# An encoder layer on eight cores: the first k step of keys/values and of both query groups put ahead of the second

**Profile.** One profiled execution on the slowest core, in us unless ns is written; L12 is line 12 of the kernel. 1 busy time (PEld: TensorE's weight loads), 2 busy tenths in 40 slices (PEclk: granted clock), 3 DMA queues, 4 the chain that ended last, 5 costly groups with the idle time before them and its releaser, 6 DMA issues.

```text
span 142.9 us, 2339 instructions; the slowest of 8 cores (141.0 to 142.9 us)
## 1 busy us (share of the span) xinstructions
PE 135.2 (95%) x783; PEld 117.1 (82%) x783; DVE 113.6 (80%) x265; ACT 101.0 (71%) x216; POOL 37.8 (26%) x39
## 2 busy tenths in 40 slices
PE   6829999999999899999999999999999999999992
PEld 6708888888888899987887899999998888888881
DVE  0335899687898989968888899997999978599553
ACT  4327665787979699977999599975979649956000
POOL 1000000009384640660110225238200272800000
PEclk9995999999999999999999999999999999999999
DMA  4999999999999745341267047491004440400034
GB/s 122 169 261 337 337 315 324 335 267 385 247 307 349 275 169 180 116 147 38 114 174 266 0 149 190 165 321 64 5 0 147 147 147 0 147 0 5 0 116 178
DMA packets 8586, 25.06 MB, mean 175 GB/s; under 512 B 1216, under 2 KB 1984, under 8 KB 8576
## 3 DMA queue, kind: packets, MB, share of 16 engines
q1 hardware_dynamic: 8576, 24.93, 55.2%
HBM read 23.87 MB, written 1.05 MB: 174 GB/s over the span
## 4 chain that ended last, share of the span: by engine, by line
PE 85%; DMA 5%; DVE 4%; ACT 3%; SPq 1%; issue 1%; DVEq 0%; ACTq 0%
PE acc L1144 20%; PE acc L1126 15%; PE acc L1099 15%; PE acc L1111 8%; PE sc L983 6%; PE turn L999 6%; DMA raw<-in_w 5%; PE turn L1111 4%; PE acc L1170 3%; PE turn L1010 3%; PE sc L993 1%; PE turn L1020 1%; PE sc L1156 1%; DVE x_tok L963 1%; DVE w_split L709 1%; ACT w_split L546 1%
## 5 line engine op out<-in xcount | busy, mean ns | idle before, releaser
L709 DVE TENSOR_TENSOR w_split<-raw,w_split 128x1024 fp32r<-128x1024 f32 x34 | 41.2, 1219 | 4.6 <-ACT w_split L546 4.5
L546 ACT ACTIVATE w_split<-raw 128x1024 fp32r<-128x1024 f32 x35 | 36.5, 1054 | 6.8 <-DMA raw<-in_w 6.7
L1144 PE MATMUL acc<-xn,w_split 128*128 128x256 f32 x240 | 33.2, 288 | 0.0
L1144 PEld LDWEIGHTS acc<-xn,w_split 128*128 128x128 f32 x240 | 30.5, 191 | 1.1
L1099 PE MATMUL acc<-w_split,xn 128*128 128x512 f32 x96 | 25.4, 412 | 3.3 <-ACT w_split L610 2.6
L1099 PEld LDWEIGHTS acc<-w_split,xn 128*128 128x128 f32 x96 | 18.3, 198 | 7.5 <-ACT w_split L610 3.1
L517 POOL TENSOR_TENSOR p_score<-p_score,rinv 128x512 f32<-128x512 f32 x12 | 13.4, 1116 | 40.8 <-DVE rinv L797 40.8
L1126 PE MATMUL acc<-w_split,y_split 128*128 128x512 f32 x96 | 24.0, 395 | 0.0
L1126 PEld LDWEIGHTS acc<-w_split,y_split 128*128 128x128 f32 x96 | 17.3, 188 | 3.2
L601 ACT ACTIVATE p_score<-p_score,nmax 128x129 f32<-128x129 f32 (+1 forms) x40 | 16.5, 416 | 1.1 <-DVE nmax L768 1.1
L507 POOL TENSOR_TENSOR ur<-uvar,half 128x8 f32<-128x8 f32 (+1 forms) x8 | 13.0, 1627 | 13.5 <-DVE uvar L854 10.6
(11 more groups left out here) (103 smaller groups left out, 183.1 us busy)
## 6 DMA issues: line engine op xcount, KB each, us to landing
raw<-in_w SPq DMA_DIRECT2D x35, 512.0 KB, 5.4
x_tok<-in_x SPq DMA_DIRECT2D x2, 512.0 KB, 10.6
y<-in_memT SPq DMA_DIRECT2D x4, 256.0 KB, 9.7
gate<-in_mem SPq DMA_DIRECT2D x2, 512.0 KB, 11.5
gate<-in_xT SPq DMA_DIRECT2D x3, 320.0 KB, 8.8
out<-x_tok SPq DMA_DIRECT2D x3, 256.0 KB, 2.3
raw<-in_w SPq DMA_DIRECT2D x2, 256.0 KB, 4.9
u_norm<-in_halo SPq DMA_DIRECT2D x1, 256.0 KB, 10.4
```

Source lines behind the costliest of these rows:

```text
L546: act.activation(ws[:, j % W_RING, 0, :], raw[:, j % RAW_RING, :], ACT.Copy).then_inc(w_hi, 1)
L709: dve.tensor_tensor(ws[:, j % W_RING, 1, :], raw[:, j % RAW_RING, :], ws[:, j % W_RING, 0, :].bitcast(F32), ALU.subtract).then_inc(w_lo, 1)
L1144: last = pe.matmul(bank[:, j * TOK:(j + 1) * TOK], weights(n, b, slice(first_col + j * P, first_col + (j + 1) * P)), x_part(k, a, slice(0, ...
```

**Timings so far.**

| | before |
|---|---|
| median of 3 runs | 144.86 us (144.68 to 146.56) |
| profiled execution, its own time | 145.41 us |
| its span (slowest of 8 cores: 141.0 to 142.9) | 142.9 us |
| PE busy | 135.2 us (95%) |
| DVE busy | 113.6 us (80%) |
| ACT busy | 101.0 us (71%) |
| HBM read | 23.87 MB |

**Task.**

```python
u = rms_norm(x, norm_g[i]) @ w_in[kind][j]
u_mix, u_memq, u_gate = jnp.split(u, [MIXER_IN[kind], MIXER_IN[kind] + MEM_WIDTH], axis=-1)
y_mix = sliding_window_sink_attention(u_mix, a_q_norm_g[j], a_k_norm_g[j], a_sink[j])
y_mem = memory_cross_attention(u_memq, mem_q_norm_g[i], mk, mv)
y = jnp.concatenate([y_mix.astype(x.dtype), y_mem.astype(x.dtype)], axis=-1) * jax.nn.silu(u_gate)
x = x + y @ w_out[i]
```

**Patch.** The first units of KV, Q0 and Q1 (units 0, 4, 8) are now each loaded and split in two halves of one k step (128 x 512). PE runs k 0 of all three, then k 1 of all three, then the units as before; unit 8 thereby comes earlier by six places of ORDER. Q1 uses the loop of KV and Q0, in which each of the three passes runs over both token tiles at once. The load queue issues x 0, the three k 0 halves, x 1, the three k 1 halves, and the four loads of constants (ALiBi table, identity, gains, sinks) after unit 5 of ORDER instead of before unit 3. The slot tables of all engines are replaced by others; of them the diff shows a part.

```diff
--- before.py
+++ after.py
@@ -51,10 +51,11 @@
 P_RING = 4
 
 
-ORDER = ([0, 4, 1, 2, 3, 5, 6, 7] + list(range(8, 12)) + list(range(16, 20)) + list(range(12, 16))
+ORDER = ([0, 4, 8, 1, 2, 3, 5, 6, 7] + list(range(9, 12)) + list(range(16, 20)) + list(range(12, 16))
          + list(range(20, UNITS)))
 PLACE = {u: j for j, u in enumerate(ORDER)}
-STEP_ORDER = [2 * u + i for u in ORDER for i in range(2)]
+SPLIT = 3
+STEP_ORDER = [2 * u + i for i in range(2) for u in ORDER[:SPLIT]] + [2 * u + i for u in ORDER[SPLIT:] for i in range(2)]
 
 EARLY = 5
 X_LOADS = ((0,), (1,), (2, 3), (4, 5), (6, 7))
@@ -65,63 +66,63 @@
...
-KEYS_AT = {41: 0, 45: 1}
-Q_AT = {50: (0, 0), 53: (0, 1), 69: (1, 0), 70: (1, 1)}
-X_HI_AT = {0: 0, 1: 1, 2: 2, 3: 3, 4: 4, 5: 5, 6: 6, 7: 7}
-FIRST_HI_AT = {0: 0, 1: 1}
-ACT_SLOTS = 67
-Z_AT = {42: 0, 45: 1, 63: 2, 66: 3, 72: 4}
-SCORE_AT = {32: 0, 38: 1, 40: 2, 42: 3, 47: 4, 51: 5, 59: 6, 64: 7, 71: 8, 75: 9, 77: 10, 79: 11}
-X_LO_AT = {0: 0, 2: 1, 3: 2, 4: 3, 5: 4, 6: 5, 8: 6, 9: 7}
-FIRST_LO_AT = {0: 0, 1: 1}
-BIAS_AT = {5: 2, 7: 1, 28: 0}
-DVE_SLOTS = 88
+KEYS_AT = {42: 0, 46: 1}
+Q_AT = {51: (0, 0), 54: (0, 1), 72: (1, 0), 73: (1, 1)}
+X_HI_AT = {0: 0, 3: 1, 5: 2, 6: 3, 7: 4, 8: 5, 9: 6, 10: 7}
+FIRST_HI_AT = {0: 0, 1: 1, 2: 2, 3: 3, 4: 4, 5: 5}
+ACT_SLOTS = 69
+Z_AT = {36: 0, 43: 1, 57: 2, 60: 3, 63: 4}
+SCORE_AT = {29: 0, 31: 1, 36: 2, 38: 3, 43: 4, 46: 5, 50: 6, 56: 7, 62: 8, 63: 9, 65: 10, 69: 11}
+X_LO_AT = {0: 0, 3: 1, 5: 2, 6: 3, 7: 4, 8: 5, 9: 6, 11: 7}
+FIRST_LO_AT = {0: 0, 1: 1, 2: 2, 3: 3, 4: 4, 5: 5}
+BIAS_AT = {10: 1, 11: 2, 13: 0}
+DVE_SLOTS = 79
...
@@ -194,12 +195,12 @@
 
 def hi_count(j, half=1):
 
-    return half + 1 if j == 0 else j + 2
+    return SPLIT * half + j + 1 if j < SPLIT else SPLIT + j + 1
 
 
 def lo_count(j, half=1):
 
-    return half + 1 if j == 0 else 2 + sum(v not in POOL_UNITS for v in range(1, j + 1))
+    return SPLIT * half + j + 1 if j < SPLIT else 2 * SPLIT + sum(v not in POOL_UNITS for v in range(SPLIT, j + 1))
 
 
 def win_unit(u):
@@ -299,7 +300,7 @@
 
         const_full = sem("const_full")
         xT_full = [sem(f"xT_full{i}") for i in range(len(X_LOADS))]
-        first_full = [sem(f"first_full{i}") for i in range(2)]
+        first_full = [sem(f"first_full{i}") for i in range(2 * SPLIT)]
         raw_full = [sem(f"raw_full{i}") for i in range(RAW_RING)]
         tok_full = [sem(f"tok_full{i}") for i in range(5)]
         memT_full = [sem(f"memT_full{i}") for i in range(4)]
@@ -386,7 +387,7 @@
 
         def wait_raw(eng, j):
 
-            eng.wait_ge(raw_full[j % RAW_RING], 16 * (j // RAW_RING + (j % RAW_RING > 0)))
+            eng.wait_ge(raw_full[j % RAW_RING], 16 * (j // RAW_RING + (j % RAW_RING >= SPLIT)))
 
         def wait_unit_over(eng, j):
 
@@ -428,8 +429,9 @@
                                  xT[:, first:end]).then_inc(xT_full[i], 16)
 
             def load_half(i):
-                cols = slice(i * 512, (i + 1) * 512)
-                sp.dma_start(raw[:, 0, cols], w[ORDER[0], :, cols]).then_inc(first_full[i], 16)
+                half, j = divmod(i, SPLIT)
+                cols = slice(half * 512, (half + 1) * 512)
+                sp.dma_start(raw[:, j, cols], w[ORDER[j], :, cols]).then_inc(first_full[i], 16)
 
             def load_unit(j):
                 if j >= RAW_RING:
@@ -437,19 +439,19 @@
                 sp.dma_start(raw[:, j % RAW_RING, :], w[ORDER[j]]).then_inc(raw_full[j % RAW_RING], 16)
 
             load_x(0)
-            load_half(0)
+            for i in range(SPLIT):
+                load_half(i)
             load_x(1)
-            load_half(1)
-            load_unit(1)
+            for i in range(SPLIT, 2 * SPLIT):
+                load_half(i)
             load_x(2)
-            load_unit(2)
+            load_unit(3)
             load_x(3)
+            load_unit(4)
+            load_x(4)
+            load_unit(5)
             for dst, src in ((slope_dist[:], alibi), (ident[:], ident_d), (gn[:], gains), (snk[:], sink)):
                 sp.dma_start(dst, src).then_inc(const_full, 16)
-            load_unit(3)
-            load_x(4)
-            load_unit(4)
-            load_unit(5)
             load_unit(6)
             load_unit(7)
             sp.dma_start(x_tok[:, 0, :], x_d[0:P, :]).then_inc(tok_full[0], 16)
@@ -604,10 +606,11 @@
                 if q in X_HI_AT:
                     x_split_hi(X_HI_AT[q])
                 if q in FIRST_HI_AT:
-                    half_unit = FIRST_HI_AT[q]
-                    cols = slice(half_unit * 512, (half_unit + 1) * 512)
-                    act.wait_ge(first_full[half_unit], 16)
-                    act.activation(ws[:, 0, 0, cols], raw[:, 0, cols], ACT.Copy).then_inc(w_hi, 1)
+                    i = FIRST_HI_AT[q]
+                    half, j = divmod(i, SPLIT)
+                    cols = slice(half * 512, (half + 1) * 512)
+                    act.wait_ge(first_full[i], 16)
+                    act.activation(ws[:, j, 0, cols], raw[:, j, cols], ACT.Copy).then_inc(w_hi, 1)
                 if q in HI_AT:
                     unit_hi(HI_AT[q])
                 if q in X_STATS_AT:
@@ -798,10 +801,10 @@
                 if q in X_LO_AT:
                     x_split_lo(X_LO_AT[q])
                 if q in FIRST_LO_AT:
-                    half_unit = FIRST_LO_AT[q]
-                    cols = slice(half_unit * 512, (half_unit + 1) * 512)
-                    dve.wait_ge(w_hi, hi_count(0, half_unit))
-                    dve.tensor_tensor(ws[:, 0, 1, cols], raw[:, 0, cols], ws[:, 0, 0, cols].bitcast(F32),
+                    half, j = divmod(FIRST_LO_AT[q], SPLIT)
+                    cols = slice(half * 512, (half + 1) * 512)
+                    dve.wait_ge(w_hi, hi_count(j, half))
+                    dve.tensor_tensor(ws[:, j, 1, cols], raw[:, j, cols], ws[:, j, 0, cols].bitcast(F32),
                                       ALU.subtract).then_inc(w_lo, 1)
                 if q in BIAS_AT:
                     alibi_bias(BIAS_AT[q])
@@ -1069,9 +1072,9 @@
             for m, n in enumerate(STEP_ORDER[:LAST]):
                 s = slice_of(n)
                 step = n - s
-                place = m // 2
-
-                if s not in (KV, Q0) and n % 2 == 0:
+                place = PLACE[n // 2]
+
+                if s not in (KV, Q0, Q1) and n % 2 == 0:
                     wait_lo(pe, place)
                 if s == MEM:
                     pe.wait_ge(m_lo, step + 1)
@@ -1083,16 +1086,16 @@
                     if q in QK_AT:
                         scores(QK_AT[q])
                     bank = stage_bank[acc_bank(n, t)]
-                    if s in (KV, Q0):
+                    if s in (KV, Q0, Q1):
 
                         for a, b in PASSES if t == 0 else ():
-                            if (a, b) == (0, 0) and (m < 2 or n % 2 == 0):
+                            if (a, b) == (0, 0) and (place < SPLIT or n % 2 == 0):
                                 pe.wait_ge(w_hi, hi_count(place, n % 2))
                             elif (a, b) == (1, 0) and s == KV:
                                 pe.wait_ge(x_lo, k + 1)
-                            elif (a, b) == (0, 1) and (m < 2 or n % 2 == 0):
-                                if place == 0:
-                                    pe.wait_ge(w_lo, lo_count(0, n))
+                            elif (a, b) == (0, 1) and (place < SPLIT or n % 2 == 0):
+                                if place < SPLIT:
+                                    pe.wait_ge(w_lo, lo_count(place, n % 2))
                                 else:
                                     wait_lo(pe, place)
                             for tile in range(2):
@@ -1102,13 +1105,12 @@
                                 if k == KT - 1 and (a, b) == PASSES[-1]:
                                     last.then_inc(acc_done, 1)
                         final = k == KT - 1
-                    elif s in (Q1, MEM):
-                        if k == 0 and s == MEM:
+                    elif s == MEM:
+                        if k == 0:
                             pe.wait_ge(evac_done, EVAC_DONE[Q0, t])
                         for a, b in PASSES:
                             cols = slice(t * P, (t + 1) * P)
-                            tok = ys[:, k, a, cols] if s == MEM else x_part(k, a, cols)
-                            last = pe.matmul(bank[:], tok, weights(n, b, slice(0, 512)),
+                            last = pe.matmul(bank[:], ys[:, k, a, cols], weights(n, b, slice(0, 512)),
                                              start=(k == 0 and (a, b) == PASSES[0]),
                                              stop=(k == KT - 1 and (a, b) == PASSES[-1]))
                         final = k == KT - 1
@@ -1147,7 +1149,7 @@
                                                  start=(k == 0 and j == 0 and (a, b) == PASSES[0]),
                                                  stop=(k == KT - 1 and (a, b) == PASSES[-1]), skip_group_check=True)
                         final = k == KT - 1
```

(81 more changed lines are left out.)

**Outcome.** The kernel now needs 1.4% more time.

| | before | after |
|---|---|---|
| median of 5 runs | 145.29 us | 147.97 us |
| ratio, with 95% interval | | 1.0144 (1.0099 to 1.019) |
| span of a core, mean of all cores | 141.96 us (7 runs) | 143.30 us (3 runs) |
| span of the slowest core, mean of the same runs | 142.90 us | 145.40 us |

The kernel is slower by 1.4%, about 2.1 us; 142.3 us had been forecast. Two of the five runs of after, the profiled one (158.93 us) among them, ran with TensorE's granted clock at about 0.83 on some cores (6 and 7 in the profile): the ratio leaves these two out, and PE's rows are read from cores 0 to 5. The 7 runs of before in the table are a later set than the 3 of after; a third set of 12 gave before 142.39 and 143.40 us, so some 0.4 to 0.5 us of such a difference can lie between sets.

What follows compares the result with a forecast made beforehand. The prediction took PE, busy about 135 of 142.9 us, as the bound, so only its idle or slow time could go. It summed 144.86 - 2.8 + 0.3 = 142.3 us, range 140.6 to 145.0.

Steps and rivals of the forecast that it cites:

- The 3.9 us called removable: Near the start on PE: waits of 2.56 and 0.58 us plus 0.8 us of slow clock could go, 3.9 us in all.
- Up to 16 us PE gets 2.8 us ahead: At the start: two steps of query work between k 0 and k 1 of keys/values regain 2.8 of 3.9 us.
- Of that, 2.5 us last to the end: After the start: full DMA, busy DVE and new slot tables take back only 0.3 us of the 2.8 us.
- Constants out of the early stream make the next units earlier: Early load stream: with the constants gone from it, units 3 to 5 come a little earlier; no size of its own.
- The halves are small loads that come one after another: Early loads: second half split only at 8.78 us before; k 1 of keys/values should now start at about 11 us.
- The new slot tables may open small waits: After the start: the replaced tables may add small waits, counted within the 0.3 us charge.
- The way to the slower side: Middle of the kernel: rearranged slots leave DVE behind PE, waits exceed the gain, end at about 146.5 us; no separate chance.

**Why the prediction was wrong.**

**The main cause: half a megabyte more had to land ahead of keys/values in a stretch where DMA is full.** The kernel takes 1.4% longer instead of 1.8% less. The prediction saw that PE waits for data and gave it 2.8 us of query work to fill the holes. That work needs a unit of its own (0.5 MB) that was loaded behind all of keys/values before. DMA was busy nearly all the time (share 0.92 to 1.00 from 4.3 to 26 us), so what moves ahead delays what stands behind: the second unit of keys/values landed at 15.0 us instead of 12.3, the last of the first queries at 29.6 instead of 24.4. With the early unit's two loads left out and every matmul kept, the first gate step came 1.9 us earlier and the kernel took 1.0005 of the time before instead of 1.0144. This explains why nothing is gained at the first gate step. That the kernel ends later than before comes behind it: about 1 us from the new slot tables, and cores that lie further apart.

**The second cause: the gain was sized on the core that had most to gain.** The 3.9 us called removable (two waits of 3.1 us and a slow clock for 0.8) are those of core 1. Up to 13 us the eight cores of the kernel before waited 1.48 us on the mean, core 5 not at all, and only core 1 had the slow clock. The time is that of the slowest core, and core 5, with no wait to fill, had a span of 142.6 us against core 1's 142.9. So in that execution not more than 0.3 us was to be had as long as core 5 kept its time (an estimate from the two spans).

Point by point:

- *Up to 16 us PE gets 2.8 us ahead.* Right on core 1, wrong as a size for the kernel. There the hole of 2.56 us and the stretch at a mean granted clock of 0.60 are gone, and the first six projection steps end 3.1 us earlier (the same matmuls counted in both kernels). On the mean of the cores they end at 16.68 us instead of 17.50, 0.8 us earlier.
- *Of that, 2.5 us last to the end.* This step failed as well. The prediction named the full DMA, but charged 0.3 us for all that follows. Measured as means of the cores, the lead was 1.34 us at the end of keys/values (which came at 26.74 us, not 25.30, with two query steps more done) and -0.11 us at the first gate step (45.31 against 45.20). On the way PE waited 0.6 to 1.6 us on half of the cores for the last of the six half units, 0.89 and 0.60 us on two for late query units, and 0.72 us on five of six for DVE at the transposes of the keys. These are 1.5 us on the mean, and the kernel before had 0.45 us of waits from 13 us on.
- *Constants out of the early stream make the next units earlier.* Right as far as it goes, and worth nothing: with the constants loaded early again the unit behind them landed 1.5 us later, keys/values ended 1.4 us later, and the first gate step came at the same 45.3 us. The wait only changes its place.
- *The halves are small loads that come one after another.* Seen, but whether small loads cost rate by themselves stays open. From 13 to 20 us DMA moved 304 GB/s in place of 329 at a share of 0.97 and 1.00. But two other executions with the same loads moved 279 and 286, and one with two more units split in halves 270, so the effect is not told from the scatter.
- *The new slot tables may open small waits.* Right in kind, and under-sized: they were inside the 0.3 us. From the first gate step to the last matmul the kernel takes 95.20 us in place of 94.15, the same on every core to 0.4 us. With the old tables behind the new start that stretch took 94.70 us, and from the memory projection on 78.21 us, as before, against 78.96: 0.75 us belongs to the late tables. There two of GpSimd's products on score tiles take 1.94 us in place of 1.04, and the DVE operation behind one of them 1.53 in place of 0.69, because they now fall together. The page "SBUF — State Buffer" of the Trainium skill, section "SBUF: two separate sides", says that a DVE operation with two inputs in SBUF and a GpSimd operation that reads SBUF exclude each other for a whole instruction. The trace agrees with it: GpSimd started at 107.62 us under a DVE split that ended at 108.66, and took 0.90 us more than alone; the next DVE operation in turn took 0.84 us more. That these collisions make the 0.75 us of PE is likely but not shown.
- *The way to the slower side.* It was named as DVE falling behind PE in the middle, with 146.5 us. That is a part of it (0.72 us at the keys), but the bytes ahead of keys/values are the larger part, and they were not in it.

The sum, in means of a core: no lead at the first gate step, 1.05 us more behind it. The mean span rises by 1.3 us (141.96 to 143.30, from two sets of runs). The time is that of the slowest core, and this rises by 2.5 us (142.90 to 145.40): the cores lie further apart, the slowest 2.1 us over the mean in place of 0.9. What spreads them is open. With the constants early it was 1.5 us in three runs, with unit 8 not loaded 1.8 us in nine. Cores differ in when their first loads land (first matmul from 4.8 to 7.6 us). Before, two late cores needed 38.6 us from there to the gate, the others 40.1, so they caught up; after, two late ones needed 39.9 and the others 39.4. But with the last half unit split one place earlier, and else the same kernel, three late cores needed 39.0 and the others 40.1, so the catching up isn't lost for good.

A kernel with the old slot tables behind the new start took 1.030: keys/values end 1.8 us later than those tables expect, and the transposes of the keys waited 1.2 to 1.9 us for DVE on every core. Extra query work ahead of keys/values thus delays the chain that hangs on keys/values, and with those tables that chain has little slack.

Not tried: the new order with the first load of x by tokens (0.5 MB, tied to a place of ORDER) put back behind the last unit of the first queries, which would take 0.5 MB out of the way of the unit that was 5.2 us late.

**What to carry to other kernels.**

The time of a kernel on several cores is that of the slowest: add up what a change can remove on every core, and ask first what the core gains that has nothing to remove. Where DMA is full, a hole in PE is paid in bytes: before filling it with other work, count the bytes that this work needs and what they push back, at the GB/s of the window; 0.5 MB at 300 GB/s is 1.7 us, and the holes that it was to fill were 1.5 us on the mean core. Follow a gained microsecond to the next point where both kernels have done the same work, here the first gate step, and compare there, on all cores; the timeline at the place of the change shows a success that the kernel does not have. Work put on slots by hand also needs a look at pairs of engines: on one core DVE and GpSimd were busy 3.2 and 3.7 us longer with nearly the same operations (267 for 265, and 39) in other places.

**What the hardware showed that was not expected.**

- GpSimd's product on a score tile of 128x512 took 1.04 us in most places and up to 1.94 in others, and four operations of it on y and gate took 5.1 us in all in the kernel before (1.29 each) and 7.1 us after (1.80 each), with nothing changed but their time. With the old late tables they were 5.1 us again.
- From 13 to 20 us DMA moved from 270 to 329 GB/s at a share of 0.96 to 1.00 in seven traced kernels, and 304, 279 and 286 in three of them with the same loads in the same order; a full share does not say how much arrives.
- After the change, ACT began to split the first half unit between 4.1 us (core 1) and 6.6 us (core 4) in the same execution, with the same loads issued; before it was 4.1 us (core 3) to 6.9 us (core 5), so another core was late.
